# The output projection moved into the last group of every layer, with an accumulating DMA for the residual

**Trace summary.** How to read it: one execution, slowest core, us unless ns; L and a number is a source line. 1 busy time by engine, 2 the same in 40 slices (tenths; PEclk the granted TensorE clock), 3 DMA queues, 4 the chain that set the end, 5 groups by cost and what they waited for, 6 DMA issues and landing times.

```text
span 3541.4 us, 86936 instructions; the slowest of 8 cores (3515.1 to 3541.4 us)
## 1 busy us (share of the span) xinstructions
PE 2815.4 (79%) x23832; PEld 1560.6 (44%) x23832; DVE 2307.9 (65%) x3911; ACT 2090.0 (59%) x4491; POOL 2128.7 (60%) x2666
## 2 busy tenths in 40 slices
PE   4888888878888888868788888886977777777768
PEld 2555555544333333324455555554533333333323
DVE  5555555535888888875555555553567878778783
ACT  4677776655666666643566666665455656556540
POOL 6555555413888888883555455542167878778870
PEclk9999999998888888859999999998987788768957
DMA  6311221136766676659322222221777778775755
GB/s 156 61 41 38 42 49 40 36 112 150 138 129 133 132 132 132 125 116 268 91 47 47 47 48 46 39 45 20 231 133 117 112 120 142 110 113 102 129 103 193
DMA packets 837806, 359.88 MB, mean 102 GB/s; under 512 B 646928, under 2 KB 811408, under 8 KB 837344
## 3 DMA queue, kind: packets, MB, share of 16 engines
q1 hardware_dynamic: 654432, 228.22, 30.7%
q0 software_dynamic: 103488, 58.72, 13.1%
q10 hardware_dynamic: 79424, 67.39, 6.4%
HBM read 171.25 MB, written 101.06 MB: 77 GB/s over the span
## 4 chain that ended last, share of the span: by engine, by line
PE 40%; issue 15%; DVE 15%; POOL 13%; DMA 8%; ACT 6%; SPq 1%; DVEq 1%; ACTq 1%; POOLq 0%
POOL sb_work L1372 10%; PE ps L489 9%; DVE sb_work L1186 8%; PE ps L628 6%; PE ps L460 6%; DMA sb_work<-sb_work 5%; PE ps L595 4%; PE ps L682 4%; PE ps L541 3%; DVE sb_work L1155 2%; PE ps L706 2%; ACT sb_work L906 2%; PE ps L547 2%; PE ps L718 2%; ACT ps L935 1%
## 5 line engine op out<-in xcount | busy, mean ns | idle before, releaser
L1372 POOL TENSOR_TENSOR sb_work<-sb_work 128x896 bf16<-128x896 f32 (+9 forms) x816 | 1123.4, 1388 | 252.8 <-DVE sb_work L1186 157.5
L1186 DVE TENSOR_TENSOR_SCAN sb_work<-ps,sb_cf 128x640 f32<-128x640 f32 (+8 forms) x528 | 809.2, 1567 | 231.3 <-ACT ps L935 126.0
L935 ACT ACTIVATE ps<-ps 128x896 f32<-128x896 f32 (+9 forms) x816 | 607.5, 758 | 386.0 <-PE ps L682 343.6
L906 ACT ACTIVATE sb_work<-ps,sb_cf 128x512 bf16<-128x512 f32 (+1 forms) x1024 | 661.5, 664 | 225.7 <-PE ps L595 220.7
L489 PE MATMUL ps<-sb_wi,sb_hT 128*128 128x512 bf16 (+1 forms) x2112 | 645.2, 396 | 27.8 <-DVE sb_qk L1076 24.9
L1186 DVE TENSOR_TENSOR_SCAN sb_work<-ps,sb_work,sb_cf 128x640 f32<-128x640 f32 (+5 forms) x288 | 522.3, 1853 | 62.1 <-ACT ps L935 38.6
L682 PE MATMUL ps<-sb_kT,sb_q 64*128 64x512 bf16 (+3 forms) x1392 | 433.5, 404 | 127.2 <-DVE sb_work L1186 116.2
L628 PE MATMUL ps<-sb_Vb,sb_work 128*128 128x129 bf16 x4352 | 467.5, 227 | 81.6 <-ACT sb_work L906 51.8
L628 PEld LDWEIGHTS ps<-sb_Vb,sb_work 128*128 128x128 bf16 x4352 | 326.5, 101 | 396.7 <-issue 254.0
L595 PE MATMUL ps<-sb_q,sb_kT 128*128 128x128 bf16 x4352 | 449.5, 226 | 0.0
L541 PE MATMUL ps<-sb_wi,sb_hT 128*128 128x256 bf16 (+1 forms) x2112 | 299.5, 291 | 46.8 <-ACT sb_kf L866 24.6
(11 more groups left out here) (99 smaller groups left out, 3621.3 us busy)
## 6 DMA issues: line engine op xcount, KB each, us to landing
sb_work<-xp SPq DMA_DIRECT2D x64, 512.0 KB, 6.5
sb_wi<-win POOLq DMA_DIRECT2D x32, 1024.0 KB, 10.6
k0p<-sb_stg SPq DMA_DIRECT2D x128, 128.0 KB, 1.9
v0p<-sb_stg SPq DMA_DIRECT2D x128, 128.0 KB, 2.0
x1p<-sb_work ACTq DMA_DIRECT2D x32, 512.0 KB, 3.9
k1p<-sb_stg ACTq DMA_DIRECT2D x128, 128.0 KB, 2.3
v1p<-sb_stg ACTq DMA_DIRECT2D x128, 128.0 KB, 2.9
sb_work<-x1p SPq DMA_DIRECT2D x32, 512.0 KB, 5.9
```

The costliest lines, as they stand in the source:

```text
L906: ins = act.activation(out=o_, in_=i_, func=AF.Exp, bias=cf[:, F_BT + g * 16 + x["d"]:F_BT + g * 16 + x["d"] + 1])
L935: act.activation(out=z, in_=z, func=AF.Sigmoid, scale=-0.125).then_inc(sem["act_sg"], 1)
L1186: dve.tensor_tensor_scan(out=WW[:nq, h, cc:cc + wd][:, ::-1], data0=z[:, ::-1], data1=m_, initial=1.0 if x["first"] else WW[:nq, h, cc + w ...
L1372: pool.tensor_tensor(out=a16[n % NA][:nq, 0:wd], in0=WW[:nq, h, cc + 1:cc + wd + 1], in1=WW[:nq, h, cc:cc + wd], op=ALU.subtract).then_inc ...
```

**Starting point.**

- median of 3 runs: 3545.02 us (3537.1 to 3558.65)
- profiled execution: 3543.05 us, span of its slowest core 3541.4 us
- spans of the 8 cores: 3515.1 to 3541.4 us
- granted TensorE clock, mean by core: 0.860 to 0.874
- TensorE matmul busy: 2815.4 us, 79%
- VectorE busy: 2307.9 us, 65%
- ScalarE busy: 2090.0 us, 59%
- GpSimd busy: 2128.7 us, 60%
- output projection (L460): 1056 matmuls, 761.8 to 3537.7 us
- DMA: 359.88 MB, mean 102 GB/s

**Reference program.**

```python
def diff_layer(x, norm_g, w_in, q_norm, k_norm, ..., subln_g, w_out, layer, past_k=None, past_v=None):
    h = rms_norm(x, norm_g)
    q, k, v, gate = jnp.split(h @ w_in, [D_A, 2 * D_A, 3 * D_A], axis=-1)
    q = rms_norm(q.reshape(b, s, H_A, 2, DH_A), q_norm)
    k = rms_norm(k.reshape(b, s, H_A, 2, DH_A), k_norm)
    ...
    o = sweep_query_blocks(core, q, k, v)       # softmax of two score sets, subtracted, times v
    o = rms_norm(o, subln_g) * (1.0 - lam_init)
    y = (o.reshape(b, s, D_A).astype(x.dtype) * jax.nn.silu(gate)) @ w_out
    return x + y, k.reshape(b, s, H_A, 2 * DH_A), v


def stick_breaking_core(q, k, v, q_pos, k_pos):
    z = jnp.einsum('bqhd,bkhd->bhqk', q.astype(jnp.float32), k.astype(jnp.float32)) * (DH_B ** -0.5)
    before = k_pos[None, :] < q_pos[:, None]
    log_beta = jax.nn.log_sigmoid(z)
    log_keep = jnp.where(before, log_beta - z, 0.0)
    log_keep_after = lax.cumsum(log_keep, axis=3, reverse=True) - log_keep
    a = jnp.where(before, jnp.exp(log_beta + log_keep_after), 0.0)
    return jnp.einsum('bhqk,bkhd->bqhd', a, v.astype(jnp.float32))


def stick_breaking_layer(x, norm_g, w_in, w_out, past_k=None, past_v=None):
    h = rms_norm(x, norm_g)
    q, k, v, gate = jnp.split(h @ w_in, [D_B, 2 * D_B, 3 * D_B], axis=-1)
    ...
    y = (o.reshape(b, s, D_B).astype(x.dtype) * jax.nn.silu(gate)) @ w_out
    return x + y, k, v
```

**Patch.** In the last group of a phase the output projection of a tile is done as two half products of 8 matmuls each. In layer 0 one half product goes into every second step, into the two banks that the input projection leaves free; 14 tiles of a phase are done so. In layer 1 one goes into each of the steps 13 to 28 and 37 to 44 of the last group, all into one bank; 12 tiles are done so. ScalarE copies each half out of its bank one step later into a staging buffer (the memory of the k and v staging), and GpSimd issues a DMA that adds the tile to the output in memory. The output holds a copy of x by then, put there by a DMA from memory to memory: in layer 0 SyncE issues all of them behind the stores of group 1, in layer 1 ScalarE issues them one at a time over groups 1 to 3. The tiles that are left (two or three in layer 0, four or five in layer 1) are done in the edge as before. In the edges between two layers of one prompt x is now loaded again for the norm, once its store or its addition has landed.

```diff
+        stage = sb("stage", [128, NST, 2, 256], F32)
+        stg = [stage[:, i] for i in range(NST)]
+        yb = [stage[:, 2 * i:2 * i + 2].rearrange("p a b c -> p (a b c)") for i in range(2)]
...
+        def woven0(si):
+
+            J, out, last = len(steps0(si)), {}, 0
+            ready = {x: i + 3 for i, kind, g, x in turns0(si) if kind == "o" and g == NG - 1}
+            for t in range(16):
+                at = max(ready[t], last + 2)
+                if at + 2 >= NG * J:
+                    break
+                out[at], out[at + 2] = (t, 0), (t, 1)
+                last = at + 2
+            return out
+
+        def woven1(si):
+
+            us, out, last = units1(si), {}, 0
+            L = len(us)
+            for t in range(16):
+                m = max(n for n, x in enumerate(us) if x["i"] == t // 4 * 4 + 3 and x["h"] == 0)
+                at = max((NG - 1) * L + m + LAG + 3, last + 1)
+                if at + 1 >= NG * L:
+                    break
+                out[at], out[at + 1] = (t, 0), (t, 1)
+                last = at + 1
+            return out
+
+        def woven(ph):
+            return (woven0, woven1)[PHASES[ph][1]](PHASES[ph][0])
+
+        def rest(ph):
+            done = {t for t, _ in woven(ph).values()}
+            return [t for t in range(tiles(PHASES[ph][0])) if t not in done]
...
+            return rest(ph - 1) if ph else [], PHASES[ph] if ph < 4 else None
+
+        def ring(ph):
+
+            out, norm = edge(ph)
+            order = []
+            for s in range(max(len(out), tiles(norm[0]) if norm else 0)):
+                if s < len(out):
+                    order.append(("o", out[s]))
+                if norm and s < tiles(norm[0]):
+                    order.append(("n", s))
+            return order
 
         def ring_x(ph, which, t):
 
...
+            def half_product(ph, t, hf, bank):
+                for g in range(NG):
+                    ins = pe.matmul(PS[:, bank, :], oT[:, g, t * 128:(t + 1) * 128], wo[:, g, hf * 512:(hf + 1) * 512], start=g == 0,
+                                    stop=g == 7)
+                ins.then_inc(sem["pe_w"], 1)
+                C.up("pe_w", (ph, t, hf))
+
...
+                    if i in outs:
+                        t, hf = outs[i]
+                        r = 2 * t + hf
+                        if r == 0:
+                            pe.wait_ge(sem["d_wo"], C("d_wo", ph))
+                        if r >= 2:
+                            pe.wait_ge(sem["act_w"], C("act_w", (ph, t - 1, hf)))
+                        else:
+                            w2, t2 = ph * NG + NG - 1, tiles(si) - 2 + (r + tiles(si)) % 2
+                            pe.wait_ge(sem["act_v"], C("act_v", (w2, t2)))
+                            pe.wait_ge(sem["dve_qb"], C("dve_qb", (w2, t2)))
+                        pe.wait_ge(sem["dve_t0"], C("dve_t0", (ph, "o", NG - 1, t)))
+                        half_product(ph, t, hf, BK_P0 + r % 2)
...
+                    if i in outs:
+                        t, hf = outs[i]
+                        if t == 0 and hf == 0:
+                            pe.wait_ge(sem["d_wo"], C("d_wo", ph))
+                        pe.wait_ge(*emptied1(ph, held[("y", t, hf)][1]))
+                        pe.wait_ge(sem["pool_oT"], C("pool_oT", (ph, (NG - 1) * len(blocks(si)) + t // 4)))
+                        half_product(ph, t, hf, BK_P1)
...
+            def empty_y(ph, t, hf, bank):
+                act.wait_ge(sem["pe_w"], C("pe_w", (ph, t, hf)))
+                if t == 0 and hf == 0:
+                    uses = sum(1 for w in STG_W.values() if w < (ph + 1) * NG)
+                    for k in range(uses - NST, uses):
+                        act.wait_ge(*stored(k))
+                        act.wait_ge(*k_cast(k))
+                        act.wait_ge(*v_cast(k))
+                if t >= 2 and hf == 0:
+                    act.wait_ge(sem["d_y%d" % (t % 2)], C("d_y%d" % (t % 2), (ph, t - 2)))
+                act.activation(out=yb[t % 2][:, hf * 512:(hf + 1) * 512], in_=PS[:, bank, :], func=AF.Copy).then_inc(sem["act_w"], 1)
+                C.up("act_w", (ph, t, hf))
+
...
+                copies = {(1 + t // 4) * len(us) + 14 + 8 * (t % 4): t for t in range(len(outs) // 2)}
+                    if i in copies:
+                        act.dma_start(out=xout(si, 1, copies[i]), in_=xin(si, 1, copies[i])).then_inc(sem["d_xc"], 16)
+                        C.up("d_xc", ("n", ph, copies[i]), 16)
+                    if i - 1 in outs:
+                        t, hf = outs[i - 1]
+                        empty_y(ph, t, hf, BK_P1)
...
+            def add_y(ph, t):
+
+                si, layer = PHASES[ph]
+                if t == 0:
+                    pool.wait_ge(sem["d_xc"], copied(ph))
+                pool.wait_ge(sem["act_w"], C("act_w", (ph, t, 1)))
+                pool.dma_start(out=xout(si, layer, t), in_=yb[t % 2], accum_op=ALU.add).then_inc(sem["d_y%d" % (t % 2)], 16)
+                C.up("d_y%d" % (t % 2), (ph, t), 16)
...
+                if which == "n" and layer:
+                    if t in edge(ph)[0]:
+                        k2, slot2 = ring_x(ph, "o", t)
+                        sp.wait_ge(sem["d_xst%d" % slot2], C("d_xst%d" % slot2, (ph, k2)))
+                    else:
+                        sp.wait_ge(sem["d_y%d" % (t % 2)], C("d_y%d" % (t % 2), (ph - 1, t)))
...
+                        if g == 1:
+                            for t in range(len(woven(ph)) // 2):
+                                sp.dma_start(out=xout(si, 0, t), in_=xin(si, 0, t)).then_inc(sem["d_xc"], 16)
```

More of the change, by code:

```diff
@@ L401, in emptied1 @@
                 return sem["act_aT"], C("act_aT", (ph, key[1]))
+            if key[0] == "y":
+                return sem["act_w"], C("act_w", (ph,) + key[1:])
             g, (kind, bi, i2) = key
@@ L408, in stored, with copied, last_y @@
             return sem["d_stg%d" % (k % NST)], 32 * (k // NST + 1)
+        def copied(ph):
+            return 16 * sum(len(woven(p)) // 2 for p in range(ph + 1))
+        def last_y(eng, ph):
+            done = sorted({t for t, _ in woven(ph).values()})
+            for t in done[-2:]:
+                eng.wait_ge(sem["d_y%d" % (t % 2)], C("d_y%d" % (t % 2), (ph, t)))
         def v_cast(k):
@@ L427, in edge, with out_product @@
         def edge(ph):
-            out = PHASES[ph - 1] if ph else None
-            norm = PHASES[ph] if ph < 4 else None
-            return out, norm, bool(out and norm and out[0] == norm[0])
+            return rest(ph - 1) if ph else [], PHASES[ph] if ph < 4 else None
[8 more added lines that the diff above has]
+            return order
         def ring_x(ph, which, t):
-            out, norm, same = edge(ph)
-            k = 2 * t + (which == "n") if out and norm and not same else t
+            k = ring(ph).index((which, t))
             return k, k % NX
[L439 to L444, removed]
         def edge_slots(ph):
-            out, norm, same = edge(ph)
+            out, norm = edge(ph)
             if norm is None:
-                return tiles(out[0])
+                return len(out)
             return tiles(norm[0]) + 6 if norm[1] == 0 else max(edge1(norm[0])) + 1
         def tensor_program(pe):
-            def out_product(ph, t):
+            def half_product(ph, t, hf, bank):
[4 more added lines that the diff above has]
+                C.up("pe_w", (ph, t, hf))
+            def out_product(ph, t, before):
                 p_ = span(t)
                 for hf in range(2):
-                    if t:
-                        pe.wait_ge(sem["dve_add"], C("dve_add", (ph, t - 1, hf)))
+                    if before is not None:
+                        pe.wait_ge(sem["dve_add"], C("dve_add", (ph, before, hf)))
                     for g in range(NG):
@@ L555, in boundary @@
             def boundary(ph):
-                out, norm, same = edge(ph)
+                out, norm = edge(ph)
                 for s in range(edge_slots(ph)):
[L558 to L561, removed]
+                    if s < len(out):
+                        out_product(ph, out[s], out[s - 1] if s else None)
                     if norm and 0 <= s - 2 < tiles(norm[0]):
@@ L782, in store_x @@
                 C.up("d_xst%d" % slot, (ph, k), 16)
-                C.at[("d_xst%d" % slot, ("all", ph))] = C.n["d_xst%d" % slot]
+                for i in range(NX):
+                    C.at[("d_xst%d" % i, ("all", ph))] = C.n["d_xst%d" % i]
             def empty_h(ph, t):
@@ L869, in boundary @@
             def boundary(ph):
-                out, norm, same = edge(ph)
+                out, norm = edge(ph)
+                if out:
+                    last_y(act, ph - 1)
                 for s in range(edge_slots(ph)):
-                    if out and s < tiles(out[0]):
-                        store_x(ph, s)
+                    if s < len(out):
+                        store_x(ph, out[s])
                     if norm is None:
@@ L877, in boundary @@
```

(23 more changed lines are left out.)

43 lines of the change are left out of this document (24 added, 19 removed).

**Predicted.** TensorE was taken to bound the edges and nearly layer 0's last groups, a serial loop layer 1's woven steps. -154 + 78 + 104 + 5 = +33 us on 3545, discounted somewhat to 3568 us; range 3500 to 3650.

**After the run.** New time over old: 1.044, so slower.

The changed kernel takes 1.044 times the time of before (95% interval 1.037 to 1.051), medians of four executions each 3732.36 us against 3545.86 us. In two of the four timed executions after, one die ran longer at a lower granted clock; they count in the median, while the ratio and its interval are of the undisturbed executions alone (3688.5 to 3721.8 us after). It is slower, and the forecast of 3568 us, with its range of 3500 to 3650, missed it.

What follows compares the result with a forecast made beforehand.

Steps and rivals of the forecast that it cites:

- The edges' gain: The four edges, where TensorE was taken as full: they shrink by 36, 33, 36 and 49 us, together 154 us.
- a fill of 8 to 12 us: Inner edges: pipe fill now exposed, about 12 us after layer 0; about 8 in the middle, where GpSimd's roots and casts remain.
- The last edge: End of the kernel: 12 tiles at 4.1 us each leave it, so it shrinks by 49 us.
- The copies of x: Copies of x and accumulating DMAs, taken together: they add perhaps 5 us.
- Layer 0's last groups: TensorE nearly full: a half product every second step adds 0.7 us to each of 56 steps, 39 us each phase, 78 together.
- Layer 1's last groups: Serial loop through one bank, 3.7 us a step: 48 us each phase, less 4 slack, plus about 8 for clock; 104 together.
- the low clock: Layer 1's last groups: about 8 us added where the granted clock is still 0.50.

**Why the prediction was wrong.**

The change takes most of the output projection out of the edges (the stretches between the attention phases) and puts it, as half products of 8 matmuls of 512 columns, into the steps of each phase's last group. The forecast was +33 us, shaded to +23, and the stages measured +168. Of the 135 us between +33 and +168, 66 are gain that the edges did not give, 42 are the copies of x, and 27 are extra cost in the last groups.

1. **The edges' gain: forecast 154 us, measured 88. This is the step that failed.** The prediction took TensorE as full in the edges, and so expected that matmuls removed there come off the time, less a fill of 8 to 12 us in the inner edges. The kernel before, with seven of eight output-projection matmuls left out of its edges and nothing else changed, got back 16.7, 5.3 and 14.1 us of 48, 48 and 51 in the three inner edges. In edge 1 TensorE's busy time fell by 38 us and not by 48, as its mean granted clock fell from 0.98 to 0.76, and its idle time rose by 21 us, from 3.2 to 24.6; edges 2 and 3 show the same, with 31 and 26 us more idle time. The middle edge was not full to begin with: TensorE was idle in it for 30.6 of 134.4 us. In the changed kernel the inner edges gave 17.8, 14.2 and 13.6 us, with 25.2, 51.6 and 28.4 us of idle TensorE. What TensorE waits for there is known only in part. Moving the left-over output tiles from the start of the edge to the ninth slot gave 16 to 24 us over the three, so their load, store and reload is one part. Full DMA engines are not the rest, as their mean share is 0.58 to 0.69. Behind the start a tile takes 3.6 us in edge 1 where it took 4.9, and what sets that pace stays open. The last edge was forecast at 49 and gave 42.5, since there the tiles' loads and stores leave too; leaving out the matmuls alone gave 9.2 of 51, with the DMA engines at 0.98 and 1.00 of their time.

2. **The copies of x: forecast "perhaps 5 us" together with the adding DMAs, measured 47.** With the copies left out and a plain store for the addition, the first seven groups of every phase returned to the times of the kernel before within 2.1 us each. Across the variants that keep the copies the cost was 32 to 47 us. The copies occupy no compute engine but take time on the DMA engines. In layer 0, 14 of 512 KB were issued in a row by the engine that issues the k and v stores, and the stores of k then landed after 10.7 us instead of 1.9; how much of layer 0's 15 us this delay makes was not measured. In layer 1, where they cost 31 us, TensorE's waits for transposed tiles (by DMA) rose from 8.9 to 27.3 us in one stretch of 260 us, and were 10.2 without the copies. The additions themselves cost little: 6 us in the last groups, by the kernel without them.

3. **Layer 0's last groups: forecast 39 us each, measured 45.1 and 49.5.** The forecast is near, but its premise is not what the trace shows. The reading was that TensorE is nearly full there; it was busy 66% of these groups. A half product of 1.7 us every second step adds 0.85 us a step if nothing absorbs it, and the prediction took 0.7. With a third of TensorE's time idle there was room to absorb more, yet the groups grew by 1.6 and 1.8 us for each half product, its whole length. Two steps take 3.59 us in the trace, with 0.80 us of idle TensorE in front of a product with V that waits for its exponential. The Trainium skill says in "PSUM — Partial Sum Buffer", under "Engine vs sequencer instructions", that matmuls start and complete in program order; the half product did wait behind that product in this trace. Putting the half product ahead of it took 20.9 and 22.6 us off the two groups. That the forecast came close is therefore in part luck.

4. **Layer 1's last groups: forecast 52 us each, measured 56.7 and 57.4. This mechanism was right.** Scores, sigmoid, copy and half product follow one another because there is one bank and ScalarE takes the copy behind the sigmoid: 3.81 us a step where 3.7 was forecast. Two sizes beside it were off, on opposite sides, and how far they offset each other was not measured. The last eight steps of each phase took 5.1 to 5.2 us, and the granted clock rose from 0.52 and 0.50 to 0.83 and 0.78 over these groups, where the prediction had kept 8 us for the low clock. Taking the copy ahead of the sigmoid brought the step to between 3.2 and 3.4 us and the two groups down by 21.5 and 24.8 us.

**The main cause of the measured outcome.** The change moved 104 half products of 1.72 us, 179 us of matmuls, out of the edges, which gave back 88 us, into the last groups, where they cost 209 us. In the edges part of their time was hidden: removing such matmuls alone returned about a quarter of their length, and the rest became idle time of TensorE and slower matmuls. In the last groups they cost more than their length, since each of them became a link in a chain with ScalarE. With seven of eight woven matmuls left out the last groups fell by 122 us, and 87 us of the loss stayed; with only the two orders changed they fell by 90 us, and the kernel was still 1.018 times the kernel before. The copies of x added 47 us on top. Free TensorE time was not what was lacking, as the engine was idle for about a third of every last group before; it did not come where the order of the steps could use it.

**What to carry to other kernels.**

A busy share near 100% in a stage does not price the work in it: cut that work down in the kernel as it is, one run, and see what the stage gives back before moving it anywhere. When work is woven into a pipeline, write down for one step which engine waits for which in program order, and put the new copy ahead of the long operation that nothing new depends on; here two swaps of order were worth 90 us. Price added memory-to-memory copies by what else uses the DMA engines in that stretch, and not by how soon they land: the 24 copies that landed in 5.0 us, beside transposes by DMA, cost 31 us, and the 28 that landed in 30.2 us cost 15.

**What the runs showed of the hardware that was not expected.**

- Removing matmuls lowered TensorE's granted clock. In edge 1 the kernel before had 0.97 with TensorE busy 17.44 of 20 us; with seven eighths of the output projection gone it had 0.50, that is the 1.2 GHz level, with TensorE busy 12.66 us (766 to 786 us, core 2). In the woven steps of layer 1 it was 1.00 with eight matmuls a half product (1580 to 1600 us, core 6) and 0.50 with one (1540 to 1560 us, core 2). In edge 1 the lower clock made up about 10 of the 48 us that were taken out (an estimate: 48 less the 38 us by which TensorE's busy time fell).
- The additions in memory landed in a median of 5.8 us (layer 0) and 6.7 us (layer 1) for 512 KB, plain stores of the same tiles in 3.0 and 3.7 us, and the last groups moved by at most 1.9 us.
- A memory-to-memory copy of 512 KB landed after a median of 30.2 us where 14 were issued at once, and of 5.0 us where they were issued one at a time.
